# Reordering the front of a two-block transformer kernel: parted key and query slots, a shorter lead of modulation slots, an affine step on another engine

## What was changed

The two halves of each `key4`, `lr_key`, `key` and `query` slot of the front are no longer neighbours: modulation slots stand between them (three for `key4` 0 to 2, one or two for the others). The key slot of a quarter comes 4 modulation slots after the end of its round instead of 6. The affine step of the operand (times gain, plus shift) is done by eight ScalarE activations in place of eight VectorE tensor_scalar operations, and moves one slot later in the program; VectorE only makes the gain, one small operation per stream. The order from the first value slot on is the same as before.

```diff
+LEAD = 4
+def parted(entry, us, more=()):
+    return [(*entry, 0)] + modulation_of(us) + [(*entry, 1)] + modulation_of(more)
-UNITS = modulation_of(MODS[0] + MODS[1][:6]) + whole(("key4", 0)) + modulation_of(MODS[1][6:] + MODS[2][:6])
-UNITS += whole(("key4", 1), ("lr_key", 0)) + modulation_of(MODS[2][6:] + MODS[3][:6]) + whole(("key4", 2))
-UNITS += modulation_of(MODS[3][6:] + LATER[:6]) + whole(("key4", 3), ("lr_key", 1))
-for _n, _entry in enumerate([("key", j) for j in (5, 6, 7)] + [("query", j) for j in range(4)]):
-    UNITS += whole(_entry) + modulation_of(LATER[6 + _n:7 + _n])
-_n = 13
+UNITS = modulation_of(MODS[0] + MODS[1][:LEAD])
+UNITS += parted(("key4", 0), MODS[1][LEAD:7], MODS[1][7:] + MODS[2][:LEAD])
+UNITS += parted(("key4", 1), MODS[2][LEAD:7], MODS[2][7:] + MODS[3][:2])
+UNITS += parted(("lr_key", 0), MODS[3][2:LEAD])
+UNITS += parted(("key4", 2), MODS[3][LEAD:7], MODS[3][7:] + LATER[:LEAD])
+UNITS += parted(("key4", 3), LATER[LEAD:LEAD + 1]) + parted(("lr_key", 1), LATER[LEAD + 1:LEAD + 2])
+_n = LEAD + 2
+for _entry in [("key", j) for j in (5, 6, 7)] + [("query", j) for j in range(4)]:
+    UNITS += parted(_entry, LATER[_n:_n + 1])
+    _n += 1
...
 # ScalarE, two slots after the end of round r
                     if n == LAST[r] + 2:
+                        act.wait_ge(sem("gain_ready"), 2 * r + 2)
+                        for s in range(2):
+                            for b in range(4 * r, 4 * r + 4):
+                                f = s * KD + b
+                                ins = act.activation(blk(xf, f), blk(xf, f), ACT.Identity, scale=amod[:, f:f + 1], bias=mods[:, 2 * b + s:2 * b + s + 1])
+                            ins.then_inc(sem("operand_made"), 1)
                         for s in range(2):
                             act.wait_ge(sem("operand_made"), reached("made", "x1", 2 * r + s + 1))
                             act.activation(xs(xh, s, r), xs(xf, s, r), ACT.Copy).then_inc(sem("operand_hi"), 1)
 # VectorE, one slot after the end of round r
                         modulation(r)
                         for s in range(2):
-                            gains(s, 16, s, "g1", 4 * r, 4)
-                        own.wait()
-                        for s in range(2):
-                            for b in range(4 * r, 4 * r + 4):
-                                f = s * KD + b
-                                ins = dve.tensor_scalar(blk(xf, f), blk(xf, f), amod[:, f:f + 1], mview[:, b, s:s + 1], ALU.mult, ALU.add)
-                            ins.then_inc(sem("operand_made"), 1)
+                            f = s * KD + 4 * r
+                            dve.scalar_tensor_tensor(amod[:, f:f + 4], mview[:, 16 + 4 * r:20 + 4 * r, s], 1.0, v("g1", 4 * r, 4),
+                                                     ALU.add, ALU.mult).then_inc(sem("gain_ready"), 1)
```

More of the change, by code:

```diff
@@ L71, in modulation_of @@
     return whole(*[("mod", u) for u in us])
-UNITS = modulation_of(MODS[0] + MODS[1][:6]) + whole(("key4", 0)) + modulation_of(MODS[1][6:] + MODS[2][:6])
-UNITS += whole(("key4", 1), ("lr_key", 0)) + modulation_of(MODS[2][6:] + MODS[3][:6]) + whole(("key4", 2))
-UNITS += modulation_of(MODS[3][6:] + LATER[:6]) + whole(("key4", 3), ("lr_key", 1))
-for _n, _entry in enumerate([("key", j) for j in (5, 6, 7)] + [("query", j) for j in range(4)]):
-    UNITS += whole(_entry) + modulation_of(LATER[6 + _n:7 + _n])
-_n = 13
+LEAD = 4
[11 more added lines that the diff above has]
+    _n += 1
 for _j in range(16):
-    UNITS += [("value", _j, 0)] + modulation_of(LATER[_n:_n + 1]) + [("value", _j, 1)]
-    UNITS += modulation_of(LATER[_n + 1:_n + (4 if _j in (4, 6, 8) else 3)])
-    _n += 4 if _j in (4, 6, 8) else 3
+    _more = 4 if _j in (4, 6, 8) else 3
+    UNITS += parted(("value", _j), LATER[_n:_n + 1], LATER[_n + 1:_n + _more])
+    _n += _more
 UNITS += whole(*[("query", j) for j in range(4, 8)] + [("gate", j) for j in range(16)])
```

## What the kernel has to compute

```python
c_act, cc_act = silu(c), silu(c_ctx)
mod   = c_act  @ w_mod + b_mod          # 2048 x 12288, six parts of 2048
mod_c = cc_act @ w_mod + b_mod
sh1, sc1, gt1, sh2, sc2, gt2 = split(mod, 6)      # csh1, csc1, ... from mod_c
h  = rmsnorm(x,   g_norm1) * (1 + sc1)  + sh1
hc = rmsnorm(ctx, g_norm1) * (1 + csc1) + csh1
z  = h @ w_in                            # keys, queries, values, gates, low rank part
zc = hc @ w_in
...                                      # scans, output projection, feed-forward, second block
```

## Where the time went without the edit

| | us |
|---|---|
| median of three runs | 3042.24 (3041.92 to 3042.55) |
| profiled execution, its own time | 3042.08 |
| span of that execution | 3040.3 |
| TensorE busy, whole span | 2889.2 (95%) |
| VectorE busy, whole span | 1945.2 (64%) |
| ScalarE busy, whole span | 1449.7 (48%) |
| TensorE busy from 0 to 200 us | 163.6 |
| TensorE busy from 200 to 300 us | 100.0 |

### Its profile

One profiled execution on the slowest core, in us unless ns is written; L12 is line 12 of the kernel. 1 busy time (PEld: TensorE's weight loads), 2 busy tenths in 40 slices (PEclk: granted clock), 3 DMA queues, 4 the chain that ended last, 5 costly groups with the idle time before them and its releaser, 6 DMA issues.

```text
span 3040.3 us, 52198 instructions
## 1 busy us (share of the span) xinstructions
PE 2889.2 (95%) x21054; PEld 2662.3 (88%) x21054; DVE 1945.2 (64%) x2744; ACT 1449.7 (48%) x1820; POOL 0.2 (0%) x4
## 2 busy tenths in 40 slices
PE   7899998999898999999999999999999799999978
PEld 4467656699797999999999999999999799988978
DVE  6755665577567777777555566676544787545575
ACT  6545554544433444444444555554433554455443
POOL 0000000000000000000000000000000000000000
PEclk9999999999998999999999999999999899999989
DMA  8655665633033554555555454555454254432433
GB/s 342 223 210 205 234 237 207 234 135 136 28 139 134 185 179 179 181 185 184 178 187 181 167 186 183 179 180 183 168 186 185 97 182 153 180 128 101 168 123 125
DMA packets 92252, 530.35 MB, mean 174 GB/s; under 512 B 8240, under 2 KB 8784, under 8 KB 34912
## 3 DMA queue, kind: packets, MB, share of 16 engines
q1 hardware_dynamic: 90752, 524.32, 47.8%
q10 hardware_dynamic: 1376, 4.27, 0.4%
HBM read 526.46 MB, written 2.10 MB: 174 GB/s over the span
## 4 chain that ended last, share of the span: by engine, by line
PE 89%; DVE 7%; ACT 2%; issue 1%; DMA 0%; DVEq 0%; ACTq 0%
PE ps L1603 24%; PE ps L1604 24%; PE ps L1605 24%; PE ps L1600 2%; DVE lo L938 2%; PE ps L1602 2%; PE ps L1601 2%; PE ps L1673 2%; PE ps L1674 2%; PE ps L1921 1%; PE ps L1752 1%; PE ps L2092 1%; ACT hi L478 1%; PE ps L1798 1%; DVE ssq L921 0%
## 5 line engine op out<-in xcount | busy, mean ns | idle before, releaser
L872 DVE TENSOR_TENSOR lo<-raw,hi 128x1024 fp32r<-128x1024 f32 x700 | 853.1, 1224 | 679.7 <-ACT hi L443 678.7
L443 ACT ACTIVATE hi<-raw 128x1024 fp32r<-128x1024 f32 x700 | 736.4, 1057 | 885.0 <-PE ps L1605 873.2
L938 DVE TENSOR_TENSOR lo<-raw,hi 128x1024 fp32r<-128x1024 f32 x290 | 342.0, 1221 | 250.5 <-ACT hi L478 250.1
L478 ACT ACTIVATE hi<-raw 128x1024 fp32r<-128x1024 f32 x290 | 293.0, 1052 | 324.9 <-PE ps L1605 150.0
L1603 PE MATMUL ps<-x2h,hi 128*128 128x256 f32 x1376 | 392.0, 285 | 11.2 <-DVE x2l L883 11.2
L1604 PE MATMUL ps<-x2l,hi 128*128 128x256 f32 x1376 | 391.5, 285 | 0.0
L1605 PE MATMUL ps<-x2h,lo 128*128 128x256 f32 x1376 | 391.5, 285 | 0.0
L1603 PE MATMUL ps<-xph,hi 128*128 128x256 f32 x1024 | 290.8, 284 | 0.1
L1604 PE MATMUL ps<-xpl,hi 128*128 128x256 f32 x1024 | 290.1, 283 | 0.0
L1605 PE MATMUL ps<-xph,lo 128*128 128x256 f32 x1024 | 290.0, 283 | 0.0
L1603 PEld LDWEIGHTS ps<-x2h,hi 128*128 128x128 f32 x1376 | 261.5, 190 | 12.4 <-issue 11.2
(11 more groups left out here) (392 smaller groups left out, 6911.7 us busy)
## 6 DMA issues: line engine op xcount, KB each, us to landing
raw<-in_weights SPq DMA_DIRECT2D x491, 1024.0 KB, 4.8
xf<-in_xt SPq DMA_DIRECT2D x8, 512.0 KB, 9.8
raw<-in_weights SPq DMA_DIRECT2D x4, 768.0 KB, 4.3
R<-in_xt ACTq DMA_DIRECT2D x1, 2048.0 KB, 8.0
out<-R SPq DMA_DIRECT2D x1, 2048.0 KB, 6.3
maskn<-in_maskn ACTq DMA_DIRECT2D x1, 512.0 KB, 3.7
ptr<-in_pt ACTq DMA_DIRECT2D x2, 256.0 KB, 3.6
vec<-in_vec ACTq DMA_DIRECT2D x1, 411.5 KB, 5.5
```

The lines of the kernel that those rows point to most:

```text
L443: act.activation(HI[p % PAIR][:, c], RAW[p % RING][:, c], ACT.Copy).then_inc(hi_ready, 1)
L478: act.activation(half_of(HI, u), RAW[t % RING][:, h * SLOT // 2:(h + 1) * SLOT // 2], ACT.Copy).then_inc(hi_ready, 1)
L872: dve.tensor_tensor(LO[p % PAIR][:, c], RAW[p % RING][:, c], HI[p % PAIR][:, c].bitcast(F32), ALU.subtract).then_inc(lo_ready, 1)
L938: dve.tensor_tensor(half_of(LO, u), RAW[t % RING][:, h * SLOT // 2:(h + 1) * SLOT // 2], half_of(HI, u).bitcast(F32), ALU.subtract).then_i ...
```

## A guess before measuring

VectorE was taken to set the pace around round ends in the first 190 us, TensorE to be full from 200 us. Two gains of 6 us sum to 12 us, giving 3030 us against 3042.24 us before; range 3019 to 3042.

## On the chip

New time over old: 1.0051, so slower.

The changed kernel takes 3058.35 us (median of five runs, 3056.81 to 3059.2) against 3042.24 us before: a ratio of 1.0051, 95% interval 1.0036 to 1.0066, so 16 us slower. Its profiled execution took 3059.2 us with a span of 3057.3 us.

A forecast was written before the change was run, and what follows sets the result against it.

The forecast's parts named there:

- two terms of 6 us: First 190 us: affine step off VectorE and parted key slots, each counted as 1.5 us a round, 6 us in all.
- The parted slots: Key slots, first 190 us: splitters run ahead between halves; despite held raw buffers, 1.5 us a round gained, another 6 us.
- The forecast's strongest other way: After each parted key slot: held raw buffer starves splitters by about 4 us in four rounds; 3050 us; chance of slower 0.11.
- the forecast's reason for it: Key slots: TensorE gets a long half twice a round, splitters run ahead; two in a row left them blocked by full buffers.
- The affine step: Round ends: VectorE loses 10.7 us of work, ScalarE does it in an estimated 3 us; gain 1.5 us a round, 6 us.
- first of two stalls: Round ends: TensorE's 2.92 us wait for a `lo` half should nearly go; the 2.31 us one after `xl` should grow.
- That nothing is lost or won after 200 us: From 200 us on: TensorE is full, value slot order unchanged, so the gain should be kept whole.

## Afterwards

### Why the prediction was wrong

The main cause of the 16 us is that a parted key slot keeps its raw buffer (one of the four 1 MB buffers that all loads go through in turn) until its second half has been split, three modulation slots later, while loads are issued strictly in order: the load that needs this buffer holds up all loads behind it. Behind the first operand no load was issued for 20 us, the DMA engines stood at 0 GB/s for 14 us, and the load issued at last was 8.2 us of the critical chain. With the same work in the same order and only the two halves of eight slots loaded into separate buffers, the kernel took 3035.5 us instead of 3058.35 us. The same separate loads changed nothing in the order of before (3042.38 us).

The forecast was 3030 us, the gain made of two terms of 6 us; both came out with the wrong sign as built. A round below is the stretch from one operand of a quarter of the features to the next; the splitters are ScalarE and VectorE, which write the `hi` and `lo` part of each loaded half.

- *The parted slots.* The forecast saw the held buffer and set it aside: the stretches had room, with a DMA share of 0.64 to 0.84, and it counted a net gain of 1.5 us a round. This is the step that failed. A mean share says how much the DMA engines could still move, not whether the next load may be issued. The ring has four buffers; one was held and the three others had been emptied, so the splitters, and TensorE after them, found nothing to split until the load came. Loading the halves apart, so that no buffer was held, brought back 8.6, 7.3 and 7.6 us in three rounds. The forecast's strongest other way named the mechanism, with about 4 us in each of four rounds; its size was half of what was measured in a round.
- *The gain of the order itself* was there, and larger than the 6 us of the forecast. With a lead of 4 and the affine step on ScalarE in both, the kernel took 3046.57 us with the halves as neighbours and 3035.5 us with them parted and loaded apart: 11 us. With the affine step on VectorE besides, the parted order took 3032.15 us, 10.0 us less than before. The traces bear out the forecast's reason for it. In the kernel before ScalarE waits twice for 4.4 us for a free half buffer during the two neighbouring halves of the first key slot, and TensorE is idle for 2.27 us soon behind them; in the kernel of 3032.15 us TensorE has no idle time of 1 us or more between its first key half at 62.29 us and 91.06 us.
- *The affine step.* The forecast took it as 6 us of gain, because VectorE was the engine that limited. With that step alone moved to ScalarE the kernel took 3052.51 us, 10 us more than before; moving it back took 10.6 us from the changed kernel, but only 3.4 us where the loads came apart, with intervals that overlap (3032.15 against 3035.5 us). By the length of the three rounds it is a loss in all three pairs: 3.9, 11.3 and 6.5 us. The term was mis-read in two ways: the eight operations took 4.03 us on ScalarE, not the estimated 3 us (2.67 us on VectorE); and VectorE didn't become free, it waited 3.0 to 3.7 us a round for ScalarE's result before it could make the next `lo`. The forecast had the first of two stalls nearly go and the second grow by less. In the first round of the changed kernel the first went (2.92 us), but the second grew by 3.4 us, from 2.31 to 5.73 us; TensorE was idle in one piece for 5.7 to 6.0 us in three of the rounds, and for 1.4 us in the other.
- *That nothing is lost or won after 200 us* held for the changed kernel: it came to the first value slot 17.3 us late and ended 17.0 us late.

The Trainium skill, page "ScalarE: Activation LUTs", section "What ACT_TABLE_LOAD costs", gives an activation with a per-partition bias 280 ns plus 0.833 ns a column, 93 ns more for a second such operand, and an overlap of 93 ns between neighbours. For 256 columns that makes 586 ns for one and 493 ns a piece in a row, as an estimate from that page. The trace agrees: 586 ns for one, and 4.03 us for the eight.

The Trainium skill, page "DMA: Bandwidth & Descriptors", section "Anatomy of one DMA — SWDGE (gpsimd) path", says that DMA engines don't wait on semaphores; the wait happens on the sequencer that issues the load. The trace agrees for the loads that SyncE issues here: four of them leave it within 2 us at 76.3 us, after a wait for one `lo` operation, though three of them had free buffers.

How much of the loss is stall and how much is clock was not separated: in the first two rounds of the changed kernel the mean granted clock is 0.85, before it was 0.93 and 0.94. Why the affine step on ScalarE costs 11.3 us in the parted order and 3.9 us in the order of before stays open too. The step from 6 to 4 slots of lead was not tried alone either; with the halves neighbours, that lead and the affine step on ScalarE the kernel took 3046.57 us, less than the 3052.51 us with the affine step alone, but its rounds took longer (126.6 against 124.2 us).

### What to carry to other kernels

When work is reordered over a ring of load buffers, follow the release of each buffer first: a buffer split in two uses that drift apart is a smaller ring, and with loads issued in order it is a closed one. Give each part its own load, or keep the parts together. Moving work off the busiest engine helps only if that engine doesn't then wait, in order, for its result: look at what stands behind the moved work in both programs, not at the busy share.

### What the runs showed of the hardware

In these kernels a stall could cost more than its length. After the stall of 5.73 us at the end of the first round, TensorE came back at half its clock: in the chain of work of the kernel after, at the first matmuls of `key4` 0, steps are 0.43 us, and 0.23 us from 3.8 us later on (the levels of 1.2 and 2.4 GHz):

```profile
63.02 0.77 PE ps L1617
63.79 0.43 PE ps L1618
...
66.35 0.43 PE ps L1618
66.78 0.23 PE ps L1619
```

In the kernel before the clock fell too, but later: after its stall of 2.92 us, which ended at 57.70 us, TensorE went on at the full rate. After the second, of 2.31 us, it made four more matmuls at the full rate, and from 63.38 us it ran at half, as its chain of work shows at the modulation matmuls there:

```profile
62.65 0.23 PE ps L1674
...
63.38 0.61 PE ps L1673
63.99 0.43 PE ps L1674
```

The length of the stall alone doesn't decide it: after another stall of 2.92 us, which ended at 94.52 us, TensorE in the kernel before went on at half (granted clock 0.50 from 94.4 to 96.6 us).

Unexpected was also that the value stretch, with the same order of work, took 115.6 us at a granted clock of 1.00 in six of the eight profiled kernels (the ones before and after among them) and 118.4 us at 0.97 in the two others (the affine step alone on ScalarE; the halves loaded apart with the affine step on VectorE). What decides it was not found; it blurs comparisons of whole kernels here by some 3 us.
